# Moving the value products of the prompt's sparse attention ahead of the second probability turn in a one-core hybrid layer

## The edit

In each step of the loop, TensorE's program issues the value products of pair v - 2 after the first fill and before the second turn, and no longer after the second turn. No instruction is added or removed, and the other engines' programs are as before.

```diff
                 fill("p", 2 * v)
+                if v >= 2:
+                    p_out(v - 2)
                 if 1 <= v <= NU // 2:
                     p_turn(2 * v - 1)
-                if v >= 2:
-                    p_out(v - 2)
                 fill("p", 2 * v + 1)
```

## The program it belongs to

```python
def sparse_attend(q, k_sel, v_sel, valid):
    B, Tq = q.shape[:2]
    qg = q.reshape(B, Tq, N_KV_A, N_HEADS_A // N_KV_A, HEAD_DIM_A)
    s = jnp.einsum('bqgrd,bqkgd->bqgrk', qg, k_sel).astype(jnp.float32) * (HEAD_DIM_A ** -0.5)
    s = jnp.where(valid[:, :, None, None, :], s, -jnp.inf)
    p = jax.nn.softmax(s, axis=-1).astype(v_sel.dtype)
    o = jnp.einsum('bqgrk,bqkgd->bqgrd', p, v_sel)
    return o.reshape(B, Tq, W_A)

def dsa_prompt(q, k, v, iq, ik, iw):
    # blocks of 128 queries; each picks topk = 128 keys, then sparse_attend
    ...
```

## The kernel as it stood

| | |
|---|---|
| median of 3 runs | 1283.81 us (1282.26 to 1284.28) |
| span of the profiled execution, first to last instruction | 1280.0 us |
| mean granted TensorE clock | 0.992 |
| TensorE busy | 1206.3 us (94%) |
| VectorE busy | 707.1 us (55%) |
| ScalarE busy | 407.8 us (32%) |
| the attention loop of the prompt in the span | about 136 to 247 us |

### Its profile

How to read it: one execution, slowest core, us unless ns; L and a number is a source line. 1 busy time by engine, 2 the same in 40 slices (tenths; PEclk the granted TensorE clock), 3 DMA queues, 4 the chain that set the end, 5 groups by cost and what they waited for, 6 DMA issues and landing times.

```text
span 1280.0 us, 25157 instructions
## 1 busy us (share of the span) xinstructions
PE 1206.3 (94%) x10594; PEld 1075.2 (84%) x10594; DVE 707.1 (55%) x1126; ACT 407.8 (32%) x792; POOL 87.8 (7%) x148
## 2 busy tenths in 40 slices
PE   7999988889999999999999989999999999999994
PEld 5658765577777788898888889999999999999994
DVE  6799998433342753663574377755444444444445
ACT  2111444344223342352443332342333133132120
POOL 1100000011130430011001020000000000000000
PEclk9999999989999999999999999999999999999998
DMA  9121634142300130140132135631122212212211
GB/s 338 42 105 66 211 118 156 78 165 72 140 10 1 68 136 16 62 143 19 61 110 97 36 121 192 240 119 67 67 99 99 99 67 100 100 67 99 99 34 70
DMA packets 39506, 127.64 MB, mean 100 GB/s; under 512 B 5234, under 2 KB 17522, under 8 KB 30178
## 3 DMA queue, kind: packets, MB, share of 16 engines
q1 hardware_dynamic: 36674, 120.95, 27.0%
q0 software_dynamic: 1440, 4.56, 1.1%
q10 hardware_dynamic: 1280, 0.53, 0.2%
HBM read 111.88 MB, written 14.13 MB: 98 GB/s over the span
## 4 chain that ended last, share of the span: by engine, by line
PE 80%; DVE 10%; SPq 4%; ACT 3%; issue 3%; DMA 1%; DVEq 0%; ACTq 0%
PE ps L949 13%; PE ps L948 13%; PE ps L952 13%; PE ps L976 8%; PE ps L985 5%; PE ps L1340 4%; PE ps L987 4%; PE ps L986 4%; SPq L588 2%; PE ps L1291 2%; SPq L587 2%; DVE R L2055 2%; DVE small L2054 1%; PE ps L1077 1%; DVE small L2120 1%
## 5 line engine op out<-in xcount | busy, mean ns | idle before, releaser
L560 ACT ACTIVATE wh<-land 128x1024 fp32r<-128x1024 f32 (+1 forms) x120 | 116.2, 970 | 184.7 <-PE ps L952 184.6
L570 DVE TENSOR_TENSOR wl<-land,wh 128x1024 fp32r<-128x1024 f32 (+1 forms) x120 | 135.3, 1128 | 26.7 <-ACT wh L560 25.9
L976 PE MATMUL ps<-xn,ring 128*128 128x272 f32 x576 | 148.4, 400 | 0.0
L948 PE MATMUL ps<-xhi,wh 128*128 128x272 f32 x512 | 138.2, 288 | 2.3 <-DVE wl L570 1.2
L949 PE MATMUL ps<-hl,wh 128*128 128x272 f32 x512 | 138.2, 289 | 0.0
L949 PE MATMUL ps<-xlo,wh 128*128 128x272 f32 x512 | 138.1, 289 | 0.0
L948 PE MATMUL ps<-hh,wh 128*128 128x272 f32 x512 | 138.1, 288 | 0.0
L976 PEld LDWEIGHTS ps<-xn,ring 128*128 128x128 f32 x576 | 104.1, 190 | 24.3 <-issue 6.2
L985 PE MATMUL ps<-xhi,wh 128*128 128x272 f32 x384 | 121.3, 316 | 1.3 <-ACT pb L1652 1.3
L987 PE MATMUL ps<-xhi,wl 128*128 128x272 f32 x384 | 110.8, 289 | 0.0
L986 PE MATMUL ps<-xlo,wh 128*128 128x272 f32 x384 | 110.6, 288 | 0.0
(11 more groups left out here) (417 smaller groups left out, 2334.2 us busy)
## 6 DMA issues: line engine op xcount, KB each, us to landing
land<-in_slabs SPq DMA_DIRECT2D x48, 1024.0 KB, 4.8
ring<-in_slabs SPq DMA_DIRECT2D x17, 1024.0 KB, 6.9
gates<-R SPq DMA_DIRECT2D x24, 272.0 KB, 2.2
merge<-gates SPq DMA_DIRECT2D x24, 272.0 KB, 4.2
land<-in_slabs SPq DMA_DIRECT2D x12, 512.0 KB, 4.0
xT<-in_mks SPq DMA_DIRECT2D x8, 512.0 KB, 4.9
R<-in_kv SPq DMA_DIRECT2D x24, 128.0 KB, 2.1
pb<-in_kv SPq DMA_DIRECT2D x24, 128.0 KB, 2.0
```

What stands on the lines that cost most here:

```text
L560: act.activation(hi, src, ACT.Copy).then_inc(s["weights_hi"], 1)
L570: eng.tensor_tensor(lo, src, hi.bitcast(F32), ALU.subtract).then_inc(s["weights_lo"], 1)
L948: pe.matmul(ps[:, b + h, 0:HALF], whi[:, k], hi[k][:, c], start=a, stop=False)
L976: mm = pe.matmul(ps[:, b, 0:HALF], W[:, k, c0_:c0_ + w], xn3[:, k, cols], start=a, stop=z)
```

## Forecast, written ahead of the run

In blocks 2 and 3 no engine was full; a ring through VectorE, ScalarE and TensorE set each step. Gains of 3.2, 2.0 and 1.1 us, about 6.3 us together, gave 1277.6 us, range 1275.2 to 1280.6.

## Timing with the edit

The edit saved 0.61% of the run time.

| | before | after |
|---|---|---|
| median | 1283.65 us (1282.26 to 1284.28) | 1275.19 us (1275.06 to 1276.91) |
| ratio after to before | | 0.9939, 95% interval 0.9925 to 0.9954 |
| span of the profiled execution | 1280.0 us | 1273.5 us |
| mean granted TensorE clock | 0.992 | 0.990 |

The kernel became faster by 0.61%, which is about 7.8 us (5.9 to 9.6 by the interval). The busy times of the engines are as before: TensorE 1206.3 us, now 1207.1; VectorE 707.1, now 706.8. Only waits have gone.

A forecast was written before the change was run, and what follows sets the result against it.

The forecast's parts named there:

- The main cause: Loop, blocks 2 and 3: products moved into TensorE's idle time before the second turn, 13.2 us over 11 steps, cost nothing.
- a ring that sets the length of a step: Loop, blocks 2 and 3: chain through VectorE, ScalarE and TensorE ends each step; it shortens by the product's time.
- The price of the products: Value products' time per loop step: 0.59 us for two key chunks, 0.81 us for three, 1.02 us for four.
- The first blocks: Start of the loop: TensorE or VectorE is kept full there, so the change gives nothing.
- VectorE's cap: Loop: VectorE would bound next; its wait for scores, 8.8 us in 10 steps, up to 1.80 us, caps the gain.
- the three steps where VectorE had little slack: Three earlier loop steps with products of 0.59 us but less slack on VectorE: by estimate 1.1 us together.
- four steps with products of three chunks: Loop: four steps at 0.81 us each give 3.2 us off.
- last step and the end of the loop: Two products at 1.02 us give 2.0 us; the last has no scores behind it and ends the loop earlier itself.
- The gain stayed: Behind the loop: TensorE's work heads the chain and starts as much earlier, so the 6.3 us should stay.
- The strongest counter-case: Behind the loop: gain given back through a shifted slow stretch and another wait, 1284 us; within 0.2% had chance 0.07.

## Looking back

### Why the prediction had the right cause and a sum that was a fifth too small

The forecast was 1277.6 us, 6.3 us under the kernel before (range 1275.2 to 1280.6). Measured were 1275.19 us against 1283.65, by the ratio about 7.8 us. The measured median lies at the very edge of the range: the cause held, two terms of the sum were too small.

**The main cause.** The value products (a pair of heads' probabilities times the values, over one chunk of 128 keys in the first block and four in the last) were on a ring that sets the length of a step: row maximum on VectorE, exponentials and copy of the first turn on ScalarE, second turn, products, fill and next scores on TensorE. They now run while TensorE would stand idle for that copy, which ScalarE makes behind the exponentials. A turn is the transpose of one head's probabilities, a fill a part of an unrelated projection. In a step of the last block the products' 1.02 us left the chain, the idle time ahead of the second turn fell from 1.69 to 0.67 us, and the step from 8.40 to 7.18 us. Where the same order was kept but TensorE waited for the copy first, so that nothing overlapped, the step went back to 8.15 us and the kernel took 1280.88 us. With three quarters of the last block's products left out, the steps of the changed kernel stayed the same within 0.01 us, while those of the old order shrank from 8.40 to 7.75. The Trainium skill, page "Perfetto Trace Analysis", section "Matmuls", advises that independent matmul groups rotate through different PSUM banks so that the evacuation of one overlaps the next group's matmuls. The trace agrees in the main: the two turns share a bank, the products have another one, and between the turns they hid 1.02 us of the wait for the copy; but they ran from 221.10 to 222.19 us and the copy started at 222.12, so what they overlapped was mostly the exponentials ahead of it.

**The price of the products was the step that fell short.** The prediction took 0.81 us off a step with three chunks and 1.02 us with four, the products' own time on the chain. Measured were 1.00 and 1.22 us where VectorE left room. The 0.2 us more lie at the changes of weight shape: the products load 128 x 64 weights, the turns and fills 128 x 128, and in the old order the weight loads pause for 0.17 us ahead of the products and again behind them. In a step of the last block that is 0.85 us of loads and two pauses, 1.19 us off the ring. On the chain of waits of the kernel before, it shows as 1.02 us for the products and a fill of 1.57 us behind them, against 1.38 behind a turn, a row that the prediction did not use. With the same order but TensorE waiting for the copy ahead of the products, only the pause into the products was off the ring: a step of the last block gained 0.25 us, 0.17 of it by the pause, and the kernel 2.3 us. With the products put ahead of the next scores, both pauses stayed on the ring beside them (0.36 and 0.17 us); a step gained 0.08 us, and the kernel took 1282.43 us, which is not clear of no change. The Trainium skill, page "TensorEngine Tiling (Array Packing)", section "Key Properties", says that changing the tiling mode, not just the tile, drains TensorE. The trace agrees as far as it goes, with a pause ahead of the products and behind them and none between the loads of turns and fills. That the pause is such a drain is the Trainium skill's word; the rows show its length only.

**The first blocks gave something.** The prediction said that they keep TensorE or VectorE full and give nothing. By the row maximum of pair 7 the changed kernel was 0.67 us ahead; 0.05 us of that it had before the loop. Between the row maxima of pairs 2 and 3, TensorE did stand idle for the copy in the kernel before:

```profile
145.09 0.30 PE L1131 MATMUL ps<-cst,R 128*128 128x128 f32 x1 [0.43 <-ACT R L1705]
```

The products of one chunk, 0.37 us, slipped into that, and the fill behind the turn took 2.16 us on the chain instead of 2.35. From there to 167 us TensorE is full in both kernels, so the lead stays. It shows in the steps that end at pairs 5 and 6 (6.11 and 6.29 us instead of 6.40 and 6.61), since VectorE sets the steps ahead of them, 5.84 us in both. One short wait early in a stretch that is full afterwards shifts the whole stretch.

**VectorE's cap held.** The prediction allowed 1.1 us for the three steps where VectorE had little slack; measured were 0.15, 0.34 and 0.58, which is 1.07 us, close to what VectorE had waited for scores there (0.18, 0.39 and 0.60). The next step, with three chunks, was capped too: 0.78 us gained of 0.82 waited. In the third block the steps are now 6.37 or 6.38 us, and VectorE works through it without a wait for scores, so a shorter TensorE part would gain nothing more there; in the last block the ring still leads, with VectorE waiting up to 0.58 us a step.

**The sum, from the traces:**

| | predicted | measured |
|---|---|---|
| first blocks, to the row maximum of pair 7 (0.05 of it from ahead of the loop) | 0 | 0.67 |
| three steps with products of two chunks | 1.1 | 1.07 |
| four steps with products of three chunks | 3.2 | 0.78 + 1.01 + 1.00 + 1.01 = 3.80 |
| last step and the end of the loop | 2.0 | 1.22 + 1.12 = 2.34 |
| to the start of the sample attention | 6.3 | 7.9 |

**The gain stayed, as forecast.** The strongest counter-case was that it would be given back behind the loop in a shifted stretch of slow clock. The slow stretch moved along with the loop's end: the mean granted clock was 0.76 over 14 us, from 257 us on before and from 249 us on after, and the first 64 products of the sample attention took 3.64 us instead of 3.24. The sample attention began 7.9 us earlier, the cross-attention 7.6, the MLP 7.5. In the profiled run one more microsecond went at the very end: the final norm's four matmuls took 2.17 us at a granted clock of 0.50 (the lower of its two levels, 1.2 GHz), against 1.17 at 0.98 in the profiled run before. So the spans differ by 6.5 us and the medians by 8.5, and the ratio's 7.8 lies between them.

### What to carry to other kernels

Look for the wait inside the ring that sets a step, and for work of the same engine on that ring whose inputs are ready a step earlier: moved into the wait it cost nothing here, as it fitted into the idle time, and the next engine's slack capped what the ring gave. Price a piece of work on TensorE not by its own time alone but also by the pauses in the weight loads at its edges, and read from the chain how long the next piece takes behind it and behind something else. Judge a change of a few microseconds by the lengths of the steps in the trace: with most of the products left out in the old order, a stretch of low clock behind the last row maximum hid about 1.7 us of a gain that was added up to 5.0.

### What the runs showed of the hardware that I had not expected

Between 128 x 128 and 128 x 64 weights the weight loads paused: 0.17 us from a turn into the products and from the products into what followed at once, 0.36 us from a fill into the products. A fill of six matmul records took 1.57 us on the chain behind the products instead of 1.38 behind a turn.

The granted clock fell to 0.66 over 5 us, from 235 us on, in the kernel with the old order and one chunk of products (three of these us at 0.50, 1.2 GHz): in the 10 us ahead TensorE was busy 6.61 us, at clock 1.00, and a fill of 1.57 us took 2.70. In the kernels with full products the clock was 1.00 at that place. A stretch of low clock behind the loop, between 249 and 271 us, was in the kernel before and the changed one alike. What tells a stretch that slows from one that does not was not tried.
